# Three attentions on one core: the order of TensorE's transposes and products with V

## What was changed

The transposes of block u-2 and the products of the earlier pair of blocks are no longer two runs of eight: TensorE issues one transpose, one product, one transpose, and so on. The wait for the high and low parts of the newest block, which products had for both halves before the first of them, is now taken by halves. No operation is added, removed or resized. The last transpose of half h, which ACT waits for, is now followed by a product instead of the next half's transposes, and has three (h = 0) or seven (h = 1) products in front of it.

```diff
--- before.py
+++ after.py
@@ -1304,31 +1304,41 @@
                                       k_[kv % 2][:, h * HALF:(h + 1) * HALF], start=(j == 0), stop=(j == 1))
                 mm.then_inc(*scored.mark(name, u))
 
-            def turn_over(u):
-                e.wait_ge(*exped.at(name, u))
-                for h in range(2):
-                    if u >= 1:
-                        e.wait_ge(*num_lo.at(name, u - 1, h))
-                    for j in range(4):
-                        mm = e.transpose(p_t.half[h][:, j * P:(j + 1) * P], a.nu[u % len(a.nu)][:, (4 * h + j) * P:(4 * h + j + 1) * P],
-                                         ident)
+            def turn_over(u, h, j):
+                mm = e.transpose(p_t.half[h][:, j * P:(j + 1) * P], a.nu[u % len(a.nu)][:, (4 * h + j) * P:(4 * h + j + 1) * P],
+                                 ident)
+                if j == 3:
                     mm.then_inc(*num_turned.mark(name, u, h))
 
-            def times_v(w, part):
+            def times_v(w, part, j):
+                kv, z = kv_of((2 * w) // ST), w // 2
+                mm = e.matmul(p_o.half[z % 2][:, (w % 2) * 256:(w % 2 + 1) * 256], a.v[kv % 2][:, j, :],
+                              (a.th, a.tl)[part][w % 2][:, j, :], start=(part == 0 and j == 0),
+                              stop=(part == 1 and j == ST - 1))
+                if (part, j) == (1, ST - 1):
+                    mm.then_inc(*pv_done.mark(name, w))
+
+            def turned_with_products(u):
+                turned, w, part = u - 2 if 2 <= u < n + 2 else None, (u - 4) // 2, u % 2
                 hd, i = (2 * w) // ST, (2 * w) % ST
                 kv, z = kv_of(hd), w // 2
-                if part == 0:
-                    e.wait_ge(*num_lo.at(name, 2 * w + 1, 1))
+                if turned is not None:
+                    e.wait_ge(*exped.at(name, turned))
+                if u >= 4 and part == 0:
                     if i == 0 and (hd == 0 or kv != kv_of(hd - 1)):
                         e.wait_ge(*(v_later if kv >= 2 else v_in)[kv % 2].at(name, kv))
                     if w % 2 == 0 and z >= 2:
                         e.wait_ge(*half_res.at(name, z - 2))
-                for j in range(ST):
-                    mm = e.matmul(p_o.half[z % 2][:, (w % 2) * 256:(w % 2 + 1) * 256], a.v[kv % 2][:, j, :],
-                                  (a.th, a.tl)[part][w % 2][:, j, :], start=(part == 0 and j == 0),
-                                  stop=(part == 1 and j == ST - 1))
-                if part == 1:
-                    mm.then_inc(*pv_done.mark(name, w))
+                for h in range(2):
+                    if turned:
+                        e.wait_ge(*num_lo.at(name, turned - 1, h))
+                    if u >= 4 and part == 0:
+                        e.wait_ge(*num_lo.at(name, 2 * w + 1, h))
+                    for j in range(4):
+                        if turned is not None:
+                            turn_over(turned, h, j)
+                        if u >= 4:
+                            times_v(w, part, 4 * h + j)
 
             for u in range(n + 4):
                 if u < n:
@@ -1340,10 +1350,8 @@
                 if u == 4:
                     emptied = (name, "o"), res_done, name, n // 4 - 1
                     p_o = ps.take_at(e, ps.place["ml o", M_HEADS - 1], *emptied) if early else ps.take(e, *emptied)
-                if 2 <= u < n + 2:
-                    turn_over(u - 2)
-                if u >= 4:
-                    times_v((u - 4) // 2, u % 2)
+                if u >= 2:
+                    turned_with_products(u)
             here("PE", mix)
 
         def last_sums_place(name):
```

## The computation

```python
def block(qb):
    scores = jnp.einsum('bqkgd,bskd->bkgqs', qb, k, preferred_element_type=jnp.float32) * scale
    p = jax.nn.softmax(scores, axis=-1).astype(v.dtype)
    return jnp.einsum('bkgqs,bskd->bqkgd', p, v)
```

## Where the time went without the edit

| what | value |
|---|---|
| median of 3 runs | 3356.34 us (3353.95 to 3356.74) |
| profiled execution | 3352.59 us, its span 3350.8 us |
| PE, DVE, ACT, POOL busy | 96%, 60%, 40%, 13% of the span |
| exponentials, L1927 ACT (128x1024) | x128, mean 1123 ns |
| row maximum, L2662 DVE (128x1024) | x128, mean 1224 ns |
| high part, L1918 ACT (128x512) | x384, mean 598 ns |
| low part, L2668 DVE (128x512) | x384, mean 682 ns |
| TensorE's idle time before transposes (L1313), until `attn_tl` | 4.8 us in 11 waits |
| stretch 3100 to 3250 us (third attention): PE, DVE, ACT busy | 149.00, 132.58, 131.21 of 150 us, granted clock 1.00 |

### Its profile

The page is one execution under the profiler, slowest core; times in us unless marked ns, Lnnn a source line. Parts: engine busy times, 40 slices in busy tenths (PEclk is TensorE's granted clock), DMA queues, the critical chain, the costliest instruction groups (busy, mean ns, idle before and its releaser), DMA issues. The chain is left out here.

```text
span 3350.8 us, 39734 instructions
## 1 busy us (share of the span) xinstructions
PE 3215.6 (96%) x16070; PEld 2684.2 (80%) x16070; DVE 2021.5 (60%) x2589; ACT 1324.7 (40%) x2011; POOL 450.6 (13%) x499
## 2 busy tenths in 40 slices
PE   7999999999999689999999999979999999999998
PEld 5788888878788579878888888867879987787987
DVE  6556555544763788665555555565248886425885
ACT  4222222233334368532222222372128854213872
POOL 0010110112011113110111100001102400100330
PEclk8999999999999889999999999999999999999999
DMA  5222222226355279212222222224426512445441
GB/s 204 88 89 76 87 88 76 88 76 115 107 182 169 80 129 122 76 46 76 101 88 88 88 76 88 69 65 123 129 85 76 98 38 77 146 124 79 61 89 63
DMA packets 140759, 320.70 MB, mean 96 GB/s; under 512 B 55857, under 2 KB 73009, under 8 KB 129569
## 3 DMA queue, kind: packets, MB, share of 16 engines
q1 hardware_dynamic: 86032, 232.48, 23.9%
q0 software_dynamic: 54544, 85.68, 11.0%
HBM read 261.52 MB, written 51.10 MB: 93 GB/s over the span
## 5 line engine op out<-in xcount | busy, mean ns | idle before, releaser
L2170 DVE TENSOR_TENSOR w_lo<-w_raw,w_hi 128x1024 fp32r<-128x1024 f32 (+1 forms) x126 | 210.1, 1668 | 311.4 <-ACT w_hi L1571 311.4
L903 PE MATMUL psum<-a_hi,w_hi 128*128 128x512 f32 x704 | 276.7, 393 | 5.4 <-DVE a_lo L2315 3.8
L903 PE MATMUL psum<-a_lo,w_hi 128*128 128x512 f32 x704 | 275.4, 391 | 0.0
L903 PE MATMUL psum<-a_hi,w_lo 128*128 128x512 f32 x704 | 275.2, 391 | 0.0
L2668 DVE TENSOR_TENSOR attn_tl<-psum,attn_th 128x512 fp32r<-128x512 f32 x384 | 246.1, 682 | 4.9 <-ACT attn_th L1918 3.7
L2383 DVE SCALAR_TENSOR_TENSOR x<-psum,cols,x 128x1024 f32<-128x1024 f32 x144 | 184.4, 1282 | 94.2 <-PE psum L903 94.0
L1918 ACT ACTIVATE attn_th<-psum 128x512 fp32r<-128x512 f32 x384 | 209.3, 598 | 68.2 <-PE psum L1313 64.5
L1571 ACT ACTIVATE w_hi<-w_raw 128x1024 fp32r<-128x1024 f32 (+1 forms) x126 | 174.2, 1382 | 123.5 <-PE psum L903 39.6
L1313 PEld LDWEIGHTS psum<-mats,attn_num 128*128 128x128 f32 x1536 | 179.6, 142 | 33.8 <-issue 7.8
L1313 PE MATMUL psum<-mats,attn_num 128*128 128x128 f32 x1536 | 201.9, 275 | 4.6 <-DVE attn_tl L2668 4.6
L3334 POOL TENSOR_TENSOR sq<-w_raw 128x256 f32<-128x256 f32 x40 | 30.1, 753 | 1162.6 <-DMA w_raw<-in_w_gu 1151.2
(11 more groups left out here) (586 smaller groups left out, 8435.8 us busy)
## 6 DMA issues: line engine op xcount, KB each, us to landing
w_raw<-in_w_ada SPq DMA_DIRECT2D x52, 1024.0 KB, 5.0
w_raw<-in_w_gu SPq DMA_DIRECT2D x44, 1024.0 KB, 4.9
w_raw<-in_w_in SPq DMA_DIRECT2D x34, 1024.0 KB, 5.1
w_raw<-in_w_down SPq DMA_DIRECT2D x22, 1024.0 KB, 5.0
w_raw<-in_w_out SPq DMA_DIRECT2D x12, 1024.0 KB, 6.4
qk_hi_scratch<-p_out_hi POOLq DMA_DIRECT2D x18, 512.0 KB, 3.0
qk_lo_scratch<-p_out_lo POOLq DMA_DIRECT2D x18, 512.0 KB, 3.8
w_early<-in_w_ada SPq DMA_DIRECT2D x8, 1024.0 KB, 18.2
```

Source lines behind the costliest of these rows:

```text
L903: mm = e.matmul(bank, a[:, k * width + m * P:k * width + (m + 1) * P], b(k, h), start=(ends[0] and k == order[0] and i == 0), stop=(ends[1 ...
L2170: e.tensor_tensor(like(src, lo), src, like(src, hi.bitcast(F32)), ALU.subtract).then_inc(*w_done.mark(n, part))
```

## A guess before measuring

TensorE was taken to set the pace in the attentions, with ACT and DVE waiting for it. Cheaper pairs give 7 us less, waits 12 us more: 5 us more in sum, 3361 us, between 3338 and 3384.

## On the chip

About level: a run takes 0.44% more time than it did.

The changed kernel took 3371.5 us (median of four, 3369.23 to 3373.78) against 3355.45 us (four runs, 3353.95 to 3356.74) of the kernel before: ratio 1.0044, 95% interval 1.0032 to 1.0056, slower by 11 to 19 us.

What follows compares the result with a forecast made beforehand.

Steps and rivals of the forecast that it cites:

- ACT could start half 0 at 0.97 us behind the first transpose: In attention steps, ACT's high parts can start 0.97 us after the first transpose, against 0.64 us before.
- Alternation was to save 7 us: On TensorE, some 183 attention steps of eight transpose-product pairs, each pair 0.005 us cheaper: 7 us less.
- ACT's result copy of 0.61 us in every fourth step: Every fourth attention step, the copy delays half 0 and TensorE waits 0.1 to 0.2 us, some 45 times: 4 to 9 us.
- Longer pieces in about 25 steps: Attention steps with a further 1.0 us piece on ACT or DVE cost up to 0.4 us each, previously absorbed.

## Review

### Why the prediction was right, and which of its terms were not

**The cause.** The change made the kernel slower mainly by delaying the ends of the two transposed halves, from which ACT makes the high parts and DVE the low parts that TensorE's next transposes wait for. With the same delay but the two kinds of matmul in groups, the kernel took 3369.41 us, against 3371.5 us for the change and 3355 to 3358 us before, and its attentions were 11.5 us longer than before, against 12.2 us with the change. With half 0 on time and half 1 only about 0.5 us late, the kernel took 3358.67 us (ratio 1.0002, interval 0.9993 to 1.0012). In the changed kernel the delay accounts for about 9 of the 12.2 us; the other 3.3 us come from TensorE's quiet steps, which alternation makes 0.02 us dearer.

**How lateness becomes time.** The prediction said that ACT could start half 0 at 0.97 us behind the first transpose; it starts at 1.00 us, half 1 at 1.92 us. While ACT waits 0.32 us between the halves it can't run ahead, so its exponentials end later and no room is left for extra pieces. The timeline of ACT, DVE and TensorE around such a piece (L1917, the high part of two finished heads) after the change:

```profile
3165.89 0.20 ACT L1935 ACTIVATION_READ_ACCUMULATOR attn_num<-psum,attn_sm 128x1 f32 x1
3165.93 0.27 PE L1308 MATMUL psum<-mats,attn_num 128*128 128x128 f32 x1
3165.98 1.06 ACT L1917 ACTIVATE mix2a_hi<-attn_o 128x1024 fp32r<-128x1024 f32 x1
3166.92 1.08 ACT L1926 ACTIVATE attn_th<-psum 128x512 fp32r<-128x512 f32 x2
...
3167.55 1.29 DVE L2676 TENSOR_TENSOR attn_tl<-psum,attn_th 128x512 fp32r<-128x512 f32 x2 [0.70 <-ACT attn_th L1926]
...
3167.78 0.39 PE L1303 MATMUL psum<-attn_kl,attn_q 128*128 128x512 f32 x1
3168.39 0.30 PE L1308 MATMUL psum<-mats,attn_num 128*128 128x128 f32 x1 [0.22 <-DVE attn_tl L2676]
```

And around the same piece (L1909) before:

```profile
3151.88 1.06 ACT L1909 ACTIVATE mix2a_hi<-attn_o 128x1024 fp32r<-128x1024 f32 x1
3152.82 1.09 ACT L1918 ACTIVATE attn_th<-psum 128x512 fp32r<-128x512 f32 x2
...
3153.46 1.29 DVE L2668 TENSOR_TENSOR attn_tl<-psum,attn_th 128x512 fp32r<-128x512 f32 x2
...
3154.45 0.39 PE L1303 MATMUL psum<-attn_kl,attn_q 128*128 128x512 f32 x1
3154.68 1.04 PE L1313 MATMUL psum<-mats,attn_num 128*128 128x128 f32 x8
```

Before, the low parts began 1.22 us ahead of the next transposes (3154.68 - 3153.46), and these followed the scores at the usual 0.23 us. After, they began 0.84 us ahead, and the transposes came 0.61 us behind the last scores: 0.38 us lost in that step. ACT takes these pieces in the order of the program: the high parts start at 3166.92 us, behind the long piece of 3165.98 us, though the last transpose of half 0 had begun at 3165.93 us. The Trainium skill, "TensorE: Matmul & The Clock Gate", section "Architectural detail: the array is 16× 32×32, not 1× 128×128", says that ScalarE's queue is strictly first in, first out, and these two rows agree. Cutting that piece into two, two steps apart, made this step quiet (2.77 to 2.81 us) and the one two later long (3.23 to 3.27 us), which shows that ACT's extra work makes it; that kernel took 3370.93 us in a single run.

Six of the 16 long steps follow this piece. The ten others follow pieces of the next weights (L1567), which no run moved; in the traces five of them come where a weight piece and a result copy (L1910) stand together before the high parts, the other five, of 2.84 to 2.88 us, behind a weight piece alone, one of several in a row. A result copy alone fits. The timeline after the change shows a step with a copy alone, then one with both:

```profile
3114.90 0.27 PE L1308 MATMUL psum<-mats,attn_num 128*128 128x128 f32 x1
...
3115.63 0.60 ACT L1910 ACTIVATE sq<-psum 128x512 f32<-128x512 f32 x1
3116.11 0.61 ACT L1926 ACTIVATE attn_th<-psum 128x512 fp32r<-128x512 f32 x1
...
3116.75 0.69 DVE L2676 TENSOR_TENSOR attn_tl<-psum,attn_th 128x512 fp32r<-128x512 f32 x1 [0.24 <-ACT attn_th L1926]
...
3117.68 0.27 PE L1308 MATMUL psum<-mats,attn_num 128*128 128x128 f32 x1
...
3137.80 0.63 ACT L1567 ACTIVATE w_hi<-w_raw 128x512 fp32r<-128x512 f32 x1
3138.32 0.60 ACT L1910 ACTIVATE sq<-psum 128x512 f32<-128x512 f32 x1
3138.80 1.09 ACT L1926 ACTIVATE attn_th<-psum 128x512 fp32r<-128x512 f32 x2
```

**The direction and the size.** Forecast was 5 us more, 3361 us, in a range of 3338 to 3384 us; it was 16 us more. The direction and the main mechanism, late halves that meet ACT's longer pieces, were right. That the time fell into the range is in part luck: the range is 46 us wide, one term had the wrong sign, one cost nothing and one was missing. Of the terms:

- *Alternation was to save 7 us* (0.005 us a pair). It cost 3.3 us: undisturbed steps grew from about 2.755 us to 2.774 us. A transpose with the product behind it had been read from rounded rows as 0.22 us, 0.01 us under the sum of the two in runs; the unrounded starts of the same rows, 3103.135 and 3103.365, give 0.230 us, so the saving was rounding. After the change a pair takes 0.231 us. This is the term that was most wrong.
- *ACT's result copy of 0.61 us in every fourth step was to stall TensorE by 4 to 9 us.* Alone it does not: steps with it last 2.77 to 2.79 us, as long as others. The estimate let the delays of the copy and of half 0 add up, so that half 0 was done 2.8 to 2.9 us behind the first transpose. But the copy starts 0.73 us behind it (3115.63 - 3114.90), while ACT would otherwise wait for half 0; half 0's high part starts at 1.21 us instead of 1.00, its low part ends at 2.54 us, 0.24 us before the next transposes (3117.68), and the wait for half 1 absorbs the rest.
- *Longer pieces in about 25 steps, up to 0.4 us each, were to cost the rest of 12 us.* 16 long steps cost 4.9 us. The place was right, the number of steps too high; in the eleven longest, about 1.0 us of extra work stands on ACT, be it one piece or two.
- *The steps behind the last scores were in no term.* The ends, counted from the first scores of the last block, cost 4.3 us, 1.4 us an attention. About 0.4 us of each is the stall by the piece of two finished heads once more, in the last step with scores. For the rest: with no scores left, each group of transposes waits for the low parts of the one before, and their lateness counts in full; restoring the old order in these steps alone gave only 0.4 us of it back, because the low parts that its first transposes wait for still come late from the last alternating step (waits of 0.61 and 0.15 us, against 0.18 us before).

So three terms of similar size, lateness at ACT's extra pieces, lateness at the ends and a dearer pair, make 12.2 us. The other 4.5 us between the two profiled executions lie outside the attentions, mostly in a stretch where the granted clock was 0.89 before and 0.77 after. The kernel interleaved by fours, whose attentions cost the same as before, showed 8 us more outside them in its profile too, so this is not laid to the change; why the clock was granted in full for longer in that one execution before is open.

### What to carry to other kernels

When two kinds of work are interleaved on the engine that sets the pace, its work stays and the time at which each kind is finished moves. Ask who waits for the earlier kind: finishing it in a run and early gave the others slack of which an average busy share tells nothing, and that slack was what absorbed occasional long pieces and the drain at the end. If interleaving is wanted, try the units that the consumers wait for: halves of four cost nothing here in sum (ratio 1.0002, 2.6 us of lateness against 3.1 us of quicker steps), single pieces 0.4%. And a difference of 0.01 us between rows that are rounded to 0.01 us is no saving.

### What the runs showed of the hardware that was not expected

- Transposes and products cost nearly the same on TensorE however they are mixed: 0.109 us and 0.119 us in runs, 0.231 us for an alternating pair, so a 256-column product hid nothing of a transpose. The price of the alternation stood in the trace before: where the run of transposes met the run of products, a product followed 0.028 us behind the transpose and the next product 0.202 us behind that, 0.230 us in all, once a step. The change has eight such places in a step. The Trainium skill, "TensorE: Matmul & The Clock Gate", section "Back-to-back issue gap", gives about 81 ns for sustained matmuls of 128 columns, each with its weight load; the fp32 transposes here stand 109 ns apart, and the measurement decides.
- Groups of four made an undisturbed step quicker, 2.733 us against 2.753 us, while single pieces made it slower, 2.77 us, and three products, four transposes, four products, four transposes and one product left it at 2.755 us. The price of 0.230 us for a transpose with the product behind it gives the second and the third, not the first: there, distances within a kind are shorter, scores 0.2295 us instead of 0.2325 us and products 0.117 us instead of 0.119 us. The reason is open.
